# Mixture-of-experts stage with 128x128 stationary tiles for gate, up and down, and unread constant products between slabs

## What was changed

Gate and up: a 128x128 piece of the weights is the stationary tile and the 96 tokens are the moving operand, so the hidden units come out on partitions; four blocks share a bank, and a fourth bank each for G and U is taken from the banks of the down product. Down: 128 columns of the activations, of which 96 are an expert's tokens and 32 the next block's columns or zeros, are stationary, and 512 weight columns move. The transposes on VectorE are gone; the product of SiLU and up is written as down's stationary operand. The router's spread products are moved and use other banks. In experts 1 to 7, behind the first three slabs of gate wave 0 PE multiplies the constants `ones` and `ident` 7 times, and behind the first three slabs of gate and of up in wave 1 5 times, into a bank where nobody reads them.

```diff
+PIECE = 4
+PIECES = sum(-(-nb // PIECE) for _, nb in WAVES)
+
+def pieces(e, w):
+    return PIECES * e + sum(-(-nb // PIECE) for _, nb in WAVES[:w + 1])
...
+        self.silu = self.sg[:].rearrange("p a n -> p (a n)").rearrange("p (b n) -> p b n", n=CAP)
-        self.actT = [sb(f"actT{w}", [P, GRP, nb, 32]) for w, (b0, nb) in enumerate(WAVES)]
-        self.ye = sb("ye", [P, GRP, T])
+        self.actT = [sb(f"actT{w}", [P, nb * CAP + P - CAP]) for w, (b0, nb) in enumerate(WAVES)]
+        self.ye = sb("ye", [P, D])
...
-    G, U, DN = m.bank[0:3], m.bank[3:6], m.bank[6:8]
+    G, U, DN = m.bank[0:3] + m.bank[6:7], m.bank[3:6] + m.bank[7:8], m.bank[6:8]
...
+            def idle_turns(bank, n):
+                for _ in range(n):
+                    pe.matmul(m.bank[bank][:, 0:P], m.ones[:], m.ident[:], start=True, stop=True)
+
             def expand(key, e, w, banks, ready, q0=0, q1=KD // 2):
                 nb = waves(e)[w][1]
                 for q in range(q0, q1):
                     s = m.slab(pe, (key, e, w, q))
                     for kk in range(2):
                         k = 2 * q + kk
-                        for g in range(GRP):
-                            for cg in range(4):
-                                end = k == KD - 1 and g == GRP - 1 and cg == 3
-                                m.mm(pe, banks[g][32 * cg:32 * cg + 32, 0:32 * nb], x.he[:, e % 2, g, k, :],
-                                     chunk(s[:, kk, :], cg, nb), k == 0, k == KD - 1, ready if end else None,
-                                     skip_group_check=True)
+                        for b in range(nb):
+                            if key == "eg" and e and k == 0 and b // PIECE == 3 and b % PIECE == 0:
+                                pe.wait_ge(ye_ready.sem, 2 * e)
+                            c = b % PIECE * CAP
+                            m.mm(pe, banks[b // PIECE][:, c:c + CAP], s[:, kk, b * P:(b + 1) * P], x.he[:, e % 2, :, k, :],
+                                 k == 0 and c == 0, k == KD - 1, ready if k == KD - 1 and b == nb - 1 else None,
+                                 skip_group_check=True)
                     m.done_with_slab()
+                    if e and (w or key == "eg") and q < KD // 2 - 1:
+                        idle_turns(6 if w else 3, 7 - 2 * w)
 
             def contract(e, w):
                 nb = waves(e)[w][1]
                 for b in range(nb):
                     s = m.slab(pe, ("ed", e, w, b // 4))
-                    for g in range(GRP):
-                        for cg in range(4):
-                            first, last = w == 0 and b == 0, w == 1 and b == nb - 1
-                            end = last and g == GRP - 1 and cg == 3
-                            m.mm(pe, DN[g // 2][32 * cg:32 * cg + 32, (g % 2) * T:(g % 2 + 1) * T], x.actT[w][:, g, b, :],
-                                 s[:, b % 4, cg * T:(cg + 1) * T], first and g % 2 == 0, last, d_done if end else None,
-                                 skip_group_check=True)
+                    for h in range(2):
+                        first, last = w == 0 and b == 0, w == 1 and b == nb - 1
+                        m.mm(pe, DN[h][:], x.actT[w][:, b * CAP:b * CAP + P], s[:, b % 4, h * 512:(h + 1) * 512], first, last,
+                             d_done if last and h else None, skip_group_check=True)
...
@@ def _(act)
-                    for g in range(GRP):
-                        act.activation(x.sg[:, g, 0:32 * nb], G[g][:, 0:32 * nb], ACT.Silu).then_inc(sg_ready.sem, 1)
+                    for i, b in enumerate(range(0, nb, PIECE)):
+                        n = min(PIECE, nb - b)
+                        act.activation(x.silu[:, b:b + n, :], G[i][:, 0:n * CAP].rearrange("p (b n) -> p b n", b=n), ACT.Silu)\
+                            .then_inc(sg_ready.sem, 1)
...
@@ def _(v)
-                    for g in range(GRP):
-                        v.wait_ge(sg_ready.sem, half * e + GRP * w + g + 1)
-                        v.tensor_tensor(x.act[:, g, 0:32 * nb], x.sg[:, g, 0:32 * nb], U[g][:, 0:32 * nb], ALU.mult)\
-                            .then_inc(mul_done.sem, 1)
-                    for g in range(GRP):
-                        v.wait_ge(mul_done.sem, half * e + GRP * w + g + 1)
-                        v.transpose(x.actT[w][:, g, 0:nb, :].rearrange("p b n -> p (b n)"), x.act[:, g, 0:32 * nb])\
-                            .then_inc(at_ready.sem, 1)
+                    for i, b in enumerate(range(0, nb, PIECE)):
+                        n = min(PIECE, nb - b) * CAP
+                        v.wait_ge(sg_ready.sem, pieces(e, w - 1) + i + 1)
+                        v.tensor_tensor(x.actT[w][:, b * CAP:b * CAP + n], x.silu[:, b:b + n // CAP, :].rearrange("p b n -> p (b n)"),
+                                        U[i][:, 0:n], ALU.mult).then_inc(mul_done.sem, 1)
```

More of the change, by code:

```diff
@@ L2232, in __init__ @@
         self.second = spare[:, 2 * D:3 * D]
-        self.slot = sb("slot", [P, GRP])
+        self.slot = sb("slot", [P, 1])
         self.pos, self.g = sb("pos", [P, TT, 8]), sb("g", [P, TT, 8])
         self.count = sb("count", [1, 8])
-        self.rowT = sb("rows", [8, 2, T])
+        self.rowT = sb("rows", [P, 2, T])
         self.spread = sb("spread", [P, 2, N_EXPERTS + 1, T])
@@ L2239, in __init__ @@
         self.sel = sb("sel", [P, TT, CAP])
-        self.selT = sb("selT", [P, GRP, T])
+        self.selT = sb("selT", [P, T])
         self.he = sb("he", [P, 2, GRP, KD, 32])
         self.sg = sb("silu", [P, GRP, 512])
+        self.silu = self.sg[:].rearrange("p a n -> p (a n)").rearrange("p (b n) -> p b n", n=CAP)
         self.act = sb("act", [P, GRP, 512])
-        self.actT = [sb(f"actT{w}", [P, GRP, nb, 32]) for w, (b0, nb) in enumerate(WAVES)]
-        self.ye = sb("ye", [P, GRP, T])
+        self.actT = [sb(f"actT{w}", [P, nb * CAP + P - CAP]) for w, (b0, nb) in enumerate(WAVES)]
+        self.ye = sb("ye", [P, D])
         self.stepf = sb("steps_f", [1, 3 * N_STEPS + 1])
@@ L2412, in __init__ @@
         self.d12, self.nv = sb("d12", [P, TT, 1]), sb("nv", [P, TT, 1])
-        self.diag = x.selT[:, 0:TT, 0:P]
+        self.diag = x.selT[:].rearrange("p (t n) -> p t n", t=TT)
     def start(self):
@@ L2424, in experts @@
     nc = m.nc
-    G, U, DN = m.bank[0:3], m.bank[3:6], m.bank[6:8]
+    G, U, DN = m.bank[0:3] + m.bank[6:7], m.bank[3:6] + m.bank[7:8], m.bank[6:8]
     SC, LAST_SC = [m.bank[i] for i in range(4)], [m.bank[i] for i in range(4, 8)]
-    chunk = lambda ap, cg, nb: ap.rearrange("p (b c r) -> p c b r", c=4, r=32)[:, cg]
-    gath, he_ready, g_ready, sg_ready, u_ready, mul_done, at_ready, d_done, ye_ready, sc_ready, added, sel_ready, selT_ready, \
+    gath, he_ready, g_ready, sg_ready, u_ready, mul_done, pads_zero, d_done, ye_ready, sc_ready, added, sel_ready, selT_ready, \
         rows_ready, rows_out, sp_ready, sp_out, vchain = m.signals(18)
@@ L2437, in experts @@
     a = m.a
+    SPREAD = (0, 1, 2, 0, 1, 2, 3, 5)
     def count(eng):
@@ L2441, in count @@
         return eng.value_load(x.steps[0:1, 3 * N_STEPS:3 * N_STEPS + 1], min_val=1, max_val=N_STEPS)
-    half = GRP * 2
     with nc.Block() as block:
@@ L2505, in scatter, with spread @@
                 pe.wait_ge(selT_ready.sem, 1)
-                for hf in range(2):
-                    for g in range(GRP):
[L2508 to L2519, removed]
+                for c in range(KD):
+                    m.mm(pe, LAST_SC[c // 2][:, c % 2 * T:(c % 2 + 1) * T], x.ye[:, c * P:(c + 1) * P], x.selT[:], True, True,
+                         sc_ready if c == KD - 1 else None)
+            def spread(units):
+                for u in units:
+                    for j in range(2):
+                        m.mm(pe, m.bank[SPREAD[u]][:, j * T:(j + 1) * T], m.onehot[:, u % 4 * 2 + j, :], x.rowT[:, u // 4, :],
+                             True, True, sp_ready if j else None)
             pe.wait_ge(rt.consts.sem, 1)
@@ L2536, in _ @@
                     c = i * T + t * P
-                    m.mm(pe, m.bank[6][0:8, c:c + P], src[:, t, :], m.ident[:], True, True,
+                    m.mm(pe, m.bank[3][0:8, c:c + P], src[:, t, :], m.ident[:], True, True,
                          rows_ready if i == 1 and t == 1 else None)
@@ L2542, in _ @@
                 pe.wait_ge(he_ready.sem, e + 1)
+                if e == 1:
+                    pe.wait_ge(sp_out.sem, len(SPREAD))
                 expand("eg", e, 0, G, g_ready)
@@ L2546, in _ @@
                     pe.wait_ge(rt.rb_out.sem, 1)
-                    spread(0)
                 expand("eu", e, 0, U, u_ready)
-                if e == 0:
[L2550 to L2558, removed]
+                pe.wait_ge(sg_ready.sem, pieces(e, 0))
+                expand("eg", e, 1, G, g_ready)
+                pe.wait_ge(mul_done.sem, pieces(e, 0))
+                expand("eu", e, 1, U, u_ready)
+                pe.wait_ge(sg_ready.sem, pieces(e, 1))
+                if e == 0:
+                    spread(range(3))
```

(78 more changed lines are left out.)

## The program it belongs to

```python
def moe_swiglu(h, w_router, b_router, w_gate, w_up, w_down):
    ...
    logits = (t @ w_router).astype(jnp.float32) + b_router.astype(jnp.float32)
    top_v, top_e = lax.top_k(logits, TOP_K)
    gate = jax.nn.softmax(top_v, axis=-1)
    ...

def swiglu(h, w_gate, w_up, w_down):
    return (jax.nn.silu(h @ w_gate) * (h @ w_up)) @ w_down
```

## Baseline

| | us |
|---|---|
| time, median of 3 | 2288.18 (2286.75 to 2290.34) |
| the profiled execution's own time | 2291.82 |
| its span in the trace | 2290.1 |
| PE busy in the span | 2216.6 (97%) |
| VectorE busy | 883.7 (39%) |
| ScalarE busy | 393.3 (17%) |
| first expert matmul starts | 857.9 |

### Profiler output for the unedited kernel

How to read it: one execution, slowest core, us unless ns; L and a number is a source line. 1 busy time by engine, 2 the same in 40 slices (tenths; PEclk the granted TensorE clock), 3 DMA queues, 4 the chain that set the end, 5 groups by cost and what they waited for, 6 DMA issues and landing times. The chain is left out here.

```text
span 2290.1 us, 49032 instructions
## 1 busy us (share of the span) xinstructions
PE 2216.6 (97%) x22096; PEld 1579.4 (69%) x22096; DVE 883.7 (39%) x1657; ACT 393.3 (17%) x822; POOL 169.4 (7%) x250
## 2 busy tenths in 40 slices
PE   8999999999999999999999999999998999899998
PEld 7699889998689973535353534344446877689997
DVE  2676455452566431010000100111013374768764
ACT  0242311100233320000000010000001342224302
POOL 1000100000000012000000000000001162400000
PEclk9999999999999999999999999999999997899999
DMA  7423354434333377999999999999997211055440
GB/s 248 148 93 130 122 210 158 162 129 166 111 108 123 102 276 281 403 387 393 416 411 417 413 411 414 409 415 408 415 404 261 94 38 39 10 189 187 148 182 20
DMA packets 170559, 540.96 MB, mean 236 GB/s; under 512 B 17068, under 2 KB 35022, under 8 KB 153966
## 3 DMA queue, kind: packets, MB, share of 16 engines
q1 hardware_dynamic: 154144, 528.81, 60.0%
q10 hardware_dynamic: 14622, 4.16, 0.8%
q0 software_dynamic: 1584, 4.85, 0.5%
HBM read 532.94 MB, written 4.85 MB: 235 GB/s over the span
## 5 line engine op out<-in xcount | busy, mean ns | idle before, releaser
L183 PE MATMUL bank<-ring,moe_he 128*32 128x512 f32 (+2 forms) x6144 | 577.7, 537 | 2.8 <-DMA ring<-in_moe_w_up 2.7
L183 PEld LDWEIGHTS bank<-ring,moe_he 128*32 128x32 f32 x6144 | 198.7, 110 | 376.6 <-issue 367.7
L183 PE MATMUL bank<-hT,ring 128*128 128x128 f32 (+1 forms) x1952 | 290.7, 307 | 9.7 <-PEq L932 3.4
L183 PE MATMUL bank<-ring,moe_actT 128*32 128x256 f32 x5352 | 292.3, 379 | 1.3 <-DMA ring<-in_moe_w_down 1.3
L183 PEld LDWEIGHTS bank<-hT,ring 128*128 128x128 f32 x1952 | 263.4, 191 | 33.4 <-issue 8.8
L183 PEld LDWEIGHTS bank<-ring,moe_actT 128*32 128x32 f32 x5352 | 174.1, 110 | 116.9 <-issue 3.9
L2784 DVE TENSOR_TENSOR moe_act<-moe_silu,bank 128x512 f32<-128x512 f32 (+2 forms) x48 | 26.8, 614 | 540.4 <-PE bank L183 540.4
L183 PE MATMUL bank<-ring 128*128 128x128 f32 (+2 forms) x976 | 121.8, 284 | 1.4 <-ACT ring L826 1.4
L183 PEld LDWEIGHTS bank<-ring 128*128 128x128 f32 (+1 forms) x976 | 115.8, 190 | 4.0 <-ACT ring L826 1.8
L183 PE MATMUL bank<-kept,ring 128*128 128x256 f32 (+1 forms) x448 | 96.6, 378 | 6.1 <-PEq L1709 3.0
L183 PEld LDWEIGHTS bank<-kept,ring 128*128 128x128 f32 x448 | 83.2, 198 | 18.5 <-issue 5.4
(11 more groups left out here) (841 smaller groups left out, 2553.1 us busy)
## 6 DMA issues: line engine op xcount, KB each, us to landing
ring<-in_moe_w_down SPq DMA_DIRECT2D x55, 2048.0 KB, 19.1
ring<-in_moe_w_gate SPq DMA_DIRECT2D x32, 2048.0 KB, 23.2
ring<-in_moe_w_up SPq DMA_DIRECT2D x32, 2048.0 KB, 22.8
ring<-in_w_in SPq DMA_DIRECT2D x29, 2048.0 KB, 8.0
ring<-in_moe_w_gate SPq DMA_DIRECT2D x28, 1536.0 KB, 18.1
ring<-in_moe_w_up SPq DMA_DIRECT2D x28, 1536.0 KB, 14.6
ring<-in_w_up SPq DMA_DIRECT2D x10, 2048.0 KB, 11.9
ring<-in_w_out SPq DMA_DIRECT2D x6, 2048.0 KB, 7.9
```

The source lines that it names most:

```text
L183: ins = pe.matmul(out, lhsT, rhs, start=start, stop=stop, **kw)
```

## Measured

Run time went up by 16.9%.

The time went from 2287.47 us (2285.07 to 2290.34) to 2675.65 us (2674.15 to 2676.06): a ratio of 1.1695, with a 95% interval of 1.1675 to 1.1715, or 388 us more. The forecast was 2690 us, between 2600 and 2745.

What follows compares the result with a forecast made beforehand. The prediction took TensorE and DMA alike to bound the experts. Its terms, 8 x 42 + 7 x 11.7 - 4 = 414 us, less some 8 us, came on top of about 2285 us: 2690 us, between 2600 and 2745.

Steps and rivals of the forecast that it cites:

- both TensorE and DMA bound the experts: In the experts, 110 us each, PE is busy throughout and DMA full at 414 GB/s; more PE work lengthens every expert.
- 7 x 11.7 = 82: Unread products in seven experts: 51 matmuls, 102 x 0.115 = 11.7 us each, with no PE gaps to fill.
- a gate or up record with a 128x128 stationary tile is bound by the load of that tile: Gate and up: tile load taken as the bound, 896 x 0.114 = 102 us an expert, up 30.
- its own sum: Whole kernel: 8 x 42 + 7 x 11.7 - 4 = 414 us more, less some 8 us.
- Its deduction of 8 us: Last expert: some 8 us less, for DMA waits and the vanished spare work beside it.
- the load-bound row: Trace before: 128x128 tiles with 8 moving columns follow each other every 111 ns.
- a row with 128 moving columns: Trace before: 128x128 tiles with 128 moving columns follow each other every 115 ns.
- down becomes 112 records of 512 moving columns at 0.43 us: Down: 56 matmuls, 112 records at about 0.43 us, 48 us an expert, up 12.
- the forecast's remark on the padding: Down: the 32 padding columns are streamed for too, told with the 12 us rise.
- what VectorE saves is worth nothing: VectorE: the transposes and products saved there are off the path.
- Loads well under 60 ns: Rival, gate and up: PE falls under DMA time, 109 us an expert, about 2285 us; chances 0.02 faster, 0.02 the same.
- A load that hides behind 96 columns at 86 ns: Rival, gate and up: 96 columns stream at their own rate, still 2490 us; no chance of its own, slower overall 0.96.

## Looking back

### Why the prediction was right

The cause of the 388 us is more work for an engine that had no slack. Before the change TensorE was busy for 110 of 110 us of an expert; after it, for 160 of 160. Three parts make it up, each measured by the difference of two kernels: whole 128x128 tiles in gate and up 218 us (with these alone the kernel took 2503.90 us), whole tiles in down, with its copies and stores, 90 us more (2593.65), and the unread products 82 us (2675.65). They add up to 390 us, counted from 2285.57 us, the time of the kernel before beside these runs.

- **Step: both TensorE and DMA bound the experts, so added PE work lengthens them one for one.** The half that the sum needs held. DMA went from a full share to 0.80, and PE work taken out again came off the time: without the unread products the kernel takes 2593.65 us, 82.0 less, where the forecast had 7 x 11.7 = 82. By the starts in the two traces the experts give 80 of it (11.4 us in each of seven), and the executions themselves spread over 12 us, so it is chance that the two agree to the microsecond. The products filled no gap, and the granted clock is 1.00 in the experts with and without them. That DMA would have held a faster kernel at 109 us an expert was not tested: no run brought PE below it.

- **Step: a gate or up record with a 128x128 stationary tile is bound by the load of that tile, about 114 ns, and not by its 96 moving columns, about 86 ns.** It held, and it is the main term: gate and up took 72.2 us an expert before and 99.7 after, in 896 records. With the stationary tile cut to 64 columns the record fell to 83.6 ns and the time by 172 us; with the moving columns cut from 96 to 64 the record stayed at 112 ns and the time at 2593 us; with 32 moving columns, in a stretch at full clock, it took 103 ns. The evidence was in the trace of before: four records with 8 moving columns but 128x128 tiles, spaced by 111 ns. The term was slightly too large: by the starts a record takes 99.7 / 896 = 111.3 ns and not 114, which is 8 x 2.3 = 18 us, more than the 14 us by which the forecast of 2690 us missed; the forecast stood 4 us below its own sum. Its deduction of 8 us, for waits in the last expert and spare work that vanishes, held: the first and the last expert together took 82 us more, where its terms give 84. The better figure was that of the load-bound row, and the forecast had moved it towards that of a row with 128 moving columns.

  The Trainium skill's page "TensorE: Matmul & The Clock Gate", section "LDWEIGHTS (loading the stationary operand)", says that the load takes about its number of columns divided by 1.2 in ns, whatever the rows. By that, an estimate is 107 ns for 128 columns and 53 ns for 64. For 128 the runs are near it: 111 to 113 ns a record with 64 or 96 moving columns, 103 ns with 32. For 64 no run here shows the load by itself; the 83.6 ns with 96 moving columns are only an upper bound.

- **Step: down becomes 112 records of 512 moving columns at 0.43 us, 12 us more an expert, since its 32 padding columns are streamed for too.** The size held: 432 ns a record, 11.5 us by the starts, and 90 us in all between the kernels with the old and the new form of down. The load is not what costs there (the load side was idle for 205.8 of down's 386 us), nor are the 32 padding columns: with them cut off the time is 2592.31 us, the same. The cost is in the moving columns. In the old form four tiles of 32 token columns lay side by side, each with its own 256 weight columns, and a set of four took 4 x 292.3 / 5352 = 0.218 us; three groups of tokens make 3 x 256 = 768 column steps a block. Now it is 2 x 512 = 1024 steps at nearly the same rate (385.8 / 892 = 0.432 us for 512). So the forecast's remark on the padding is right only in the sense that every weight column passes once for 96 tokens where there is room for 128.

- **Step: what VectorE saves is worth nothing.** The 48 transposes are gone from the trace, VectorE's busy time fell from 883.7 to 856.9 us, and the time shows none of it: in the experts PE waited for VectorE neither before nor after (before, it waited 4.0 us in all, for DMA; after, for nothing).

- **The rivals that were named** did not come about. Loads well under 60 ns, so that DMA sets the time at 2285 us, asked for a spacing that no gate or up record with a 128-column tile came near: the shortest was 103 ns. A load that hides behind 96 columns at 86 ns, for 2490 us, would have shown in a record that shrinks with its moving columns; from 96 to 64 it did not.

### What to carry to other kernels

In float32, with a new stationary tile for each matmul, read the spacing from records with few moving columns: here it was 103 to 113 ns with 128 stationary columns whatever moved (8 to 96 columns), and 84 ns with 64 stationary and 96 moving columns. When few tokens meet many weights, try the tokens as the stationary tile: 32 tokens as the tile, four column groups side by side, gave in 72 us the product that took 100 us with the weights as tiles. Before products that nobody reads are put in, look in the trace for a gap that they would fill or a lower clock that they would cure; here it showed neither, and they cost about their own length.

### What the runs showed of the hardware that was not expected

The granted clock fell while TensorE's records left no gap. With 128x128 tiles and 32 moving columns in seven of eight gate and up matmuls it was 1.00 for the first 4 us, in which nearly all records still had 96 moving columns, 0.88 in the next 5 and then 0.50 (1.2 GHz in place of 2.4). It came back without a pause in the work: during the 32 records with 96 moving columns that open up's first wave, from 903.7 us on, it rose from 0.50 to 1.00; it was still 1.00 between 910.0 and 913.5 us, where only 32 columns moved, and 0.50 again from 917 us on. Over a whole gate and up phase it was 0.55 to 0.56, and 1.00 in down. The kernel took 3180.93 us in one execution, 587 us more than the one with three times the moving columns. With 64 and with 96 moving columns and the same tiles the clock stayed at 1.00. So leaving moving columns out made the kernel slower by 23%. What in the records the clock answers to was not examined further.
